# A hybrid decoder step on one core: output projection by tokens, routing by chunks, first expert gathered alone

## The chip, the core and the metric

The program runs on one core of a Trainium2 chip. The core has TensorE (PE, matrix products into the banks of PSUM), VectorE (DVE), ScalarE (ACT), GpSimd (POOL), SyncE (SP, here only a queue of transfers) and 16 DMA engines. A matrix product has a stationary operand, loaded first, and a moving one, streamed past it; in fp32 each product shows as two records in the trace. The metric is the device time of one execution in microseconds (us); lower is better.

## The reference

The step handles 256 prompt tokens and 8 sample tokens of 1024 features, all fp32.

```
xn   = rms_norm(h, norm_mix);  q, k, v, u = split(xn @ w_in)
attn = window_attention(q, k, v)               # 512 features
ssm  = s5(u)                                   # 512 features
mixed = concat(rms_norm(attn, norm_attn_out), rms_norm(ssm, norm_ssm_out))
h = h + mixed @ w_out                          # (264, 1024) x (1024, 1024)
hn = rms_norm(h, norm_ffn)
logits = hn @ w_router + b_router              # 32 experts
gates  = softmax over the top 4 logits
for e in range(32):                            # w_up 1024 x 2048, w_down 1024 x 1024
    act = swiglu(hn @ w_up[e] + b_up[e]);  acc += gates[:, e] * (act @ w_down[e] + b_down[e])
h = h + acc
h = h + sigmoid(rms_norm(h, norm_ple) @ w_ple_gate) * (p @ w_ple_proj)
y = rms_norm(h, norm_final)
```

## The kernel before

The tokens are held in three chunks (`CHUNKS`): two of 128 prompt tokens (0 and 1) and one of 8 sample tokens (2). The first stage does input projection, state-space scan and attention. It ends with the gated products of the scan (line 767), small state transposes and the one-column product of line 725. The stage that the change touches begins behind line 725 and ends where the first expert's up product begins (line 926).

**Projection and norms.** The two norms over the halves of the mix are applied to the inputs of the output projection. The projection (line 804) computes features by tokens: 8 blocks of 128 features, each 8 products with a block of `w_out` stationary and 264 tokens moving. ScalarE copies each block, TensorE turns it back to tokens (line 794), VectorE adds it to `x_tok` (line 1610). When all chunks are summed, ScalarE takes squares and roots (lines 1233, 1099), VectorE scales the rows into `n_tok` (line 1318), TensorE turns them (line 815) and VectorE applies the norm's weights while it copies (line 1616).

**Routing.** The logits of all tokens are one product of 32 by 264 (line 822), turned back (line 832). VectorE chooses the four best (lines 1632 to 1641), builds the masks and the gates (lines 1648 to 1656); the counts of tokens per expert are short products over the masks (lines 850 to 853); line 1660 makes each token's rank in its expert, and line 1674 the selection matrices of four experts. The eight blocks of `p @ w_ple_proj` (`embedding`, line 841) stand between these steps on TensorE.

**Experts.** An expert has 64 slots. Four experts form a quad. `gather` (line 910) fetches the rows of four experts with 24 products of 256 columns; `up` (lines 921 and 926) adds the bias and multiplies 64 slots by `w_up`; VectorE and ScalarE make the activation; line 933 turns it, `down` (line 943) multiplies by `w_down`, and `combine` (line 869) scatters the outputs back. Inside a quad, the next quad's gather stands behind the fourth expert's up product. An expert with more than 64 tokens is visited again after the 32 (here one visit); its gather (line 1003) is 24 products of 64 columns.

**Weights.** `ring_up` has 8 slots of 1 MB and `ring_dn` has 4 pairs of 1 MB: together one expert. SyncE issues transfers in order (lines 397 and 404): the 8 up slots of the next expert, each once the present expert's products have read that slot (`up_free`), then the 4 down slots, each once the present expert's down products have read it (`dn_free`). `w_out` lies in `ring_dn` at first, so the first expert's down weights wait for the projection (`mix_ps`). The bias table `b_up` is loaded from ScalarE's queue (line 1252), behind ScalarE's copies of the embedding blocks (line 1247), and the first `up` waits for it (`ld_bup`).

## Time and profile before

| | us |
|---|---|
| three runs: lowest, median, highest | 1312.22, 1314.96, 1316.99 |
| the profiled execution | 1311.35 |
| its span | 1309.6 |
| TensorE busy in the span | 1174.1 (90%) |
| VectorE, ScalarE, GpSimd busy | 353.8, 171.9, 95.4 |

The span runs from the first to the last instruction of the profiled execution. The granted clock is a share of TensorE's 2.4 GHz, so 0.50 means 1.2 GHz. The DMA engines moved 438.56 MB, at 335 GB/s over the span.

### The profile page before, as it was taken

What the parts mean: (1) busy time and instruction counts of PE and PEld (TensorE: products, weight loads), DVE (VectorE), ACT (ScalarE), POOL (GpSimd) and SP (SyncE); (2) the same over time, 40 slices, a digit from 0 to 9 for tenths busy, and PEclk for the clock granted to TensorE, in tenths of its full rate; (3) what the DMA queues carried; (4) which work ended last, traced back from release to release, by engine and by line L of the source; (5) the groups of instructions that cost most, each with busy time, mean ns of one, the idle gap of its engine ahead of it and who ended that gap; (6) DMA issues with size and microseconds to landing.
All of it is one profiled execution on the core that took longest, in us unless ns stands there. A gap on an engine that the chain in (4) does not pass through costs nothing.

```text
span 1309.6 us, 14918 instructions
## 1 busy us (share of the span) xinstructions
PE 1174.1 (90%) x5551; PEld 546.2 (42%) x5551; DVE 353.8 (27%) x693; ACT 171.9 (13%) x330; POOL 95.4 (7%) x211
## 2 busy tenths in 40 slices
PE   3997888999999999999899998999998999999875
PEld 2754566533433343334334333433343343334264
DVE  6799823212111111121211111111212111111133
ACT  2113322110011001010100100100011001100022
POOL 4674400000000000000000000000000000000000
PEclk9997889998999999999999999999999999997988
DMA  8413033299999999999999999999999999999600
GB/s 298 148 40 158 11 131 129 79 418 418 417 394 417 418 416 417 417 417 419 418 418 417 419 418 418 417 417 417 417 418 419 417 419 416 419 416 417 279 1 34
DMA packets 89189, 438.56 MB, mean 335 GB/s; under 512 B 13632, under 2 KB 16832, under 8 KB 55344
## 3 DMA queue, kind: packets, MB, share of 16 engines
q1 hardware_dynamic: 88528, 437.60, 82.2%
q8 instruction: 25, 0.41, 0.1%
q10 hardware_dynamic: 624, 0.45, 0.1%
q14 instruction: 12, 0.10, 0.0%
HBM read 436.65 MB, written 2.41 MB: 335 GB/s over the span
## 4 chain that ended last, share of the span: by engine, by line
PE 64%; DMA 12%; DVE 10%; SPq 7%; ACT 4%; issue 3%; ACTq 0%; DVEq 0%
PE ps L926 24%; PE ps L943 14%; DMA ring_up<-in_w_up_dram 11%; PE ps L910 7%; SPq L397 4%; SPq L404 3%; PE ps L804 2%; PE ps L1065 2%; PE ps L518 2%; PE ps L921 2%; PE ps L933 1%; ACT region L1258 1%; PE ps L598 1%; PE ps L869 1%; DVE region L1720 1%
## 5 line engine op out<-in xcount | busy, mean ns | idle before, releaser
L926 PE MATMUL ps<-ring_up,region 128*64 128x512 f32 x2112 | 463.5, 594 | 5.5 <-DMA ring_up<-in_w_up_dram 5.4
L926 PEld LDWEIGHTS ps<-ring_up,region 128*64 128x64 f32 x2112 | 147.3, 137 | 319.4 <-issue 296.9
L943 PE MATMUL ps<-ring_dn,region 128*64 128x512 f32 x1056 | 242.1, 612 | 22.7 <-ACT region L1258 22.7
L1716 DVE TENSOR_SCALAR region<-ps 128x512 f32<-128x512 f32 x33 | 22.8, 692 | 718.4 <-PE ps L926 718.4
L943 PEld LDWEIGHTS ps<-ring_dn,region 128*64 128x64 f32 x1056 | 74.7, 140 | 169.1 <-issue 138.3
L910 PE MATMUL ps<-region,n_tok 128*128 128x256 f32 (+1 forms) x384 | 95.8, 394 | 0.0
L1256 ACT ACTIVATE region<-region 128x512 f32<-128x512 f32 x33 | 20.8, 631 | 497.8 <-DVE region L1716 497.8
L869 PE MATMUL ps<-region 128*128 128x264 f32 (+1 forms) x272 | 69.4, 399 | 15.0 <-DVE fb L1711 12.4
L485 POOL COPY region<-kst 128x64 f32 (+1 forms) x33 | 7.9, 239 | 1020.5 <-PE ps L926 956.0
L910 PEld LDWEIGHTS ps<-region,n_tok 128*128 128x128 f32 (+1 forms) x384 | 67.3, 188 | 31.2 <-issue 24.2
L1268 ACT ACTIVATE region<-ps 64x512 f32<-64x512 f32 x66 | 39.1, 592 | 245.8 <-PE ps L943 245.4
L869 PEld LDWEIGHTS ps<-region 128*128 128x128 f32 (+1 forms) x272 | 48.7, 189 | 44.5 <-issue 20.0
L1711 DVE TENSOR_TENSOR fb<-fb,ps 128x528 f32<-128x528 f32 x68 | 45.7, 700 | 34.2 <-PE ps L869 33.6
L1258 ACT ACTIVATE region<-ps 128x512 f32<-128x512 f32 x33 | 19.7, 597 | 163.6 <-PE ps L933 163.6
L933 PE MATMUL ps<-kst,region 128*128 128x128 f32 x132 | 21.9, 291 | 18.5 <-DVE region L1723 18.5
L921 PE MATMUL ps<-region 32*64 32x512 f32 x264 | 35.9, 612 | 2.3 <-DVE region L1698 0.9
L1698 DVE TENSOR_TENSOR region<-ps,vecs 128x512 f32<-128x512 f32 x32 | 20.6, 686 | 62.3 <-PE ps L910 62.3
L804 PE MATMUL ps<-fb,ring_dn 128*128 128x264 f32 x128 | 31.2, 408 | 1.9 <-DVE fb L1524 1.9
L518 PE MATMUL ps<-fa,ring_up 128*128 128x264 f32 x96 | 25.3, 424 | 6.2 <-issue 6.2
L1065 PE MATMUL ps<-fb,ring_up 128*128 128x264 f32 x128 | 28.9, 387 | 0.3 <-DVE fb L1799 0.3
L804 PEld LDWEIGHTS ps<-fb,ring_dn 128*128 128x128 f32 x128 | 25.8, 203 | 6.8 <-issue 2.1
L933 PEld LDWEIGHTS ps<-kst,region 128*128 128x128 f32 x132 | 15.1, 145 | 29.2 <-DVE region L1723 14.5
(347 smaller groups left out, 823.5 us busy)
## 6 DMA issues: line engine op xcount, KB each, us to landing
ring_up<-in_w_up_dram SPq DMA_DIRECT2D x264, 1024.0 KB, 19.1
ring_dn<-in_w_down_dram SPq DMA_DIRECT2D x132, 1024.0 KB, 17.9
ring_up<-in_w_in_dram SPq DMA_DIRECT2D x4, 1280.0 KB, 10.5
ring_dn<-in_w_out_dram SPq DMA_DIRECT2D x1, 4096.0 KB, 25.4
ring_up<-in_w_ple_gate_dram SPq DMA_DIRECT2D x4, 1024.0 KB, 11.5
x_tok<-in_x_prompt_dram SPq DMA_DIRECT2D x2, 512.0 KB
ring_up<-in_w_glu_dram SPq DMA_DIRECT2D x1, 1024.0 KB, 15.3
region<-in_w_ple_proj_dram SPq DMA_DIRECT2D x1, 1024.0 KB
```

Source lines behind the costliest of these rows:

```text
L397: sp.dma_start(ring_up[:, k], up_w[bass.ds(e, 1), k].rearrange("e p n -> (e p) n")).then_inc(up_in[k], 16)
L404: sp.dma_start(ring_dn[:, 2 * s:2 * s + 2], dn_w[bass.ds(e, 1), s].rearrange("e p k n -> (e p) k n")).then_inc(dn_in[s], 16)
L518: m = mm(bank(b, T), lhs(k), fa[:, k, :], start=(k == 0), stop=(k == KD - 1))
L804: m = mm(bank(o % 4, T), w_out[:, k, o * P:(o + 1) * P], fb[:, k, :], start=(k == 0), stop=(k == KD - 1))
L869: m = mm(bank(MOE_B[j] + h, T), outputs[rows_, k * P:(k + 1) * P], weights[rows_, 0:T], start=True, stop=True)
L910: m = mm(ps[:, SLOT_B[k // 2], odd * QC:(odd + 1) * QC], n_tok[0:nt, c, k * P:(k + 1) * P], sel[0:nt, c].rearrange("p a s -> p (a s)"), st ...
L921: mm(ps[64 * q:64 * q + 64, HID_B + half, :], one_hot[NE * half:NE * half + NE], b_up[NE * half:NE * half + NE, q * 512:(q + 1) * 512], st ...
L926: m = mm(ps[64 * (q % 2):64 * (q % 2) + 64, HID_B + q // 2, :], xe[:, k, slots], ring_up[:, k, q * 512:(q + 1) * 512], start=False, stop=( ...
L933: m = tr(ps[:, TURN_B, j * P:(j + 1) * P], act_v[:, j * P:(j + 1) * P], ident)
L943: m = mm(ps[64 * half:64 * half + 64, OUT_B, :], act_t[:, f % 4, 64 * (f // 4):64 * (f // 4) + 64], ring_dn[:, f, 512 * half:512 * half + ...
L1065: m = mm(bank(b_, T), w_gate[:, k, o * P:(o + 1) * P], fb[:, k, :], start=(k == 0), stop=(k == KD - 1))
L1711: V.tensor_tensor(acc, acc, out, ALU.add).then_inc(Z["cmb_read"], 1)
```

## The change

The projection now takes a chunk of tokens as the stationary operand and 512 features as the moving one, and its result is in token order at once. For chunks 0 and 1 the attention half and the scan half are separate sums in PSUM; VectorE adds the first as it is and the second times the scan norm's factor per token (`ssm_r`). The weights of those norms are multiplied into `w_out` by ScalarE beforehand (8 instructions, during the attention stage), and the weights of the next norm into `router`. The 8 sample tokens use 32 columns of TensorE per product, four products beside each other, whose four parts are summed by one more product. Each chunk is turned, routed, chosen and masked as soon as it is summed, in the order 0, 2, 1; the router multiplies the rows that are not yet normalised and the factor per token is applied to the logits. The counts are made chunk by chunk between embedding blocks. The first expert is gathered alone; its up product follows, and the other three experts of the first quad are gathered behind it. The output biases of that quad move behind its first down product.

```diff
+PP_BANK = (0, 1, 2, 3, 6, 5, 2, 3)
+ATT_O, SSM_O, NB_O = 5, 0, 2
+W_ROWS = 32
 P_BANK = ((5, 6), (5, 7))
...
-                        sp.wait_ge(Z["mix_ps"], KD)
+                        sp.wait_ge(Z["mix_ps"], 7 if s < 2 else 9)
...
+            pe.wait_ge(Z["w_out_g"], KD)
+
+            def mixed(c, k0, b0):
+
+                for half in range(2):
+                    for k in range(k0, k0 + 4):
+                        m = mm(bank(b0 + half), fb[:, k, c * P:(c + 1) * P], w_out[:, k, half * 512:half * 512 + 512],
+                               start=(k == k0), stop=(k == k0 + 3))
+                    m.then_inc(Z["mix_ps"], 1)
+                    yield half
+
...
+            list(mixed(0, 0, ATT_O))
+
...
+            pe.wait_ge(Z["ssm_sq"], KM)
...
+            list(mixed(0, 4, SSM_O))
...
+                for k0 in (0, 4):
+                    for j in range(4):
+                        m = mm(ps[32 * j:32 * j + 32, NB_O + half, :], fb[:, k0 + j, T - W_ROWS:T],
+                               w_out[:, k0 + j, half * 512:half * 512 + 512], start=(k0 == 0), stop=(k0 == 4))
+            m.then_inc(Z["mix_ps"], 1)
...
+            pe.wait_ge(Z["back_add"], 3)
+            turned(0, (0,))
+            pe.wait_ge(Z["back_add"], 4)
+            pe.wait_ge(Z["ssm_root"], 1)
+            turned(0, (1,))
+
+            for half in mixed(1, 0, ATT_O):
+                if half == 0:
+                    pe.wait_ge(Z["norm_sb"], 6 + 2)
+                    route(0, range(KD))
+                    pe.wait_ge(Z["raw_sb"], 1)
+                    for h in range(2):
+                        m = mm(ps[0:NB, NB_O + h, :], kst[:, K_NTH + W_ROWS - NB:K_NTH + W_ROWS], s_raw[:, h],
+                               start=True, stop=True)
+                    m.then_inc(Z["back_ps"], 1)
+            for half in mixed(1, 4, SSM_O):
+                if half == 0:
+                    pe.wait_ge(Z["back_add"], 7)
+                    turned(2, range(2))
...
+            pe.wait_ge(Z["back_add"], 8)
+            turned(1, (0,))
+            pe.wait_ge(Z["norm_sb"], 6 + 3)
+            route(2, range(KD))
+            pe.wait_ge(Z["back_add"], 9)
+            turned(1, (1,))
+            pe.wait_ge(Z["norm_sb"], 6 + 4)
+            route(1, range(4))
+            pe.wait_ge(Z["norm_sb"], 6 + 5)
+            route(1, range(4, KD))
 
...
             pe.wait_ge(Z["mask_sb"], 1)
+            count_masks(0, ())
+            embedding(range(2))
+            pe.wait_ge(Z["mask_sb"], 2)
+            count_masks(2, (0,))
+            embedding(range(2, 4))
+            pe.wait_ge(Z["mask_sb"], 3)
+            count_masks(1, (0, 2))
             for c, (t0, nt) in enumerate(CHUNKS):
-                for k in range(c):
-                    mm(ps[:, 5, c * NE:(c + 1) * NE], ones, mask[:, k, :], start=(k == 0), stop=False)
-                mm(ps[:, 5, c * NE:(c + 1) * NE], tri[0:nt, :], mask[0:nt, c, :], start=(c == 0), stop=True)
+                m = mm(ps[:, 4, 3 * NE:4 * NE], ones[0:nt, :], mask[0:nt, c, :], start=(c == 0), stop=(c == 2))
+            m.then_inc(Z["cnt_ps"], 1)
+            embedding(range(4, 6))
+            pe.wait_ge(Z["mask_sb"], 4)
             for c, (t0, nt) in enumerate(CHUNKS):
-                m = mm(ps[:, 5, 3 * NE:4 * NE], ones[0:nt, :], mask[0:nt, c, :], start=(c == 0), stop=(c == 2))
-            m.then_inc(Z["cnt_ps"], 1)
-            for c, (t0, nt) in enumerate(CHUNKS):
-                m = tr(ps[0:NE, 3, t0:t0 + nt], gate[0:nt, c, 0:NE], ident[0:nt, 0:nt])
+                m = tr(ps[0:NE, 7, t0:t0 + nt], gate[0:nt, c, 0:NE], ident[0:nt, 0:nt])
             m.then_inc(Z["gtr_ps"], 1)
-
-            embedding(range(6, KD))
 
 
...
+            def gather_slots(q, half, first, width):
+
+                for odd, (c, (t0, nt)), b in itertools.product(range(2), enumerate(CHUNKS), range(2)):
+                    k = 4 * half + 2 * b + odd
+                    m = mm(ps[:, (4, 5, 6, 7)[k // 2] if first else SLOT_B[k // 2], odd * width:(odd + 1) * width],
+                           n_tok[0:nt, c, k * P:(k + 1) * P],
+                           sel[0:nt, c, first:].rearrange("p a s -> p (a s)"), start=(c == 0), stop=(c == 2))
+                    if odd == 1 and c == 2:
+                        m.then_inc(Z["xg_ps"], 1)
+
...
+            def gather_one():
+
+                for k in range(KD):
+                    for c, (t0, nt) in enumerate(CHUNKS):
+                        m = mm(ps[:, 4, k * C:(k + 1) * C], n_tok[0:nt, c, k * P:(k + 1) * P], sel[0:nt, c, 0],
+                               start=(c == 0), stop=(c == 2))
+                m.then_inc(Z["xg_ps"], 1)
...
+            def gather_first():
+
+                pe.wait_ge(Z["sel_rdy"], 2)
+                pe.wait_ge(Z["by_expert_sb"], 1)
+                pe.wait_ge(Z["pp_sb"], 6)
                 for half in range(2):
...
+                    gather_slots(0, half, 1, QC - C)
...
+                pe.wait_ge(Z["xe_rdy"], 1 if place == "first" else 4 * q + 5)
                 if place == "first":
                     pe.wait_ge(ld_bup, 32)
+                    pe.wait_ge(Z["pp_sb"], 2)
 
                 up(t, slice(0, C))
                 if place == "first":
-                    output_biases(range(2))
+                    gather_first()
+                    pe.wait_ge(Z["pp_sb"], KD)
                 else:
                     combine_pair(pa - 1, 1, range(2))
                 turn_activations(t)
                 down(t)
                 turn_selection(pa)
+                if place == "first":
+                    pe.wait_ge(Z["xe_rdy"], 5)
+                    output_biases(range(2))
 
                 up(t + 1, slice(C, 2 * C))
...
+            gather_one()
+            embedding(range(6, KD))
             quad(0, "first")
...
+            def scale_w_out(ks):
+
+                for k in ks:
+                    f(w_out[:, k], w_out[:, k], ACT.Copy, scale=vecs[:, V_OUT + k:V_OUT + k + 1]
+                      ).then_inc(Z["w_out_g"], 1)
...
+                nt = CHUNKS[c][1]
                 f(top[0:nt, c, 16:20], top[0:nt, c, 0:4], ACT.Exp, bias=top[0:nt, c, 12:13],
                   accum_out=top[0:nt, c, 20:21]).then_inc(Z["w_exp"], 1)
...
+                if o == 5:
+                    act.wait_ge(Z["gtr_ps"], 1)
+                    f(gates_t[0:NE, 0:T], ps[0:NE, 7, 0:T], ACT.Copy).then_inc(Z["by_expert_sb"], 1)
...
+            V.engine_nop().then_inc(Z["region_free"], 1)
+            for half in range(2):
+                turned(0, half, half + 1)
+            inverse_root(0, 0)
+            add_attention(1, 0, 6)
+            choose(0, 0)
+            dve.wait_ge(Z["back_ps"], 1)
+            add_attention(1, 1, 7)
+            V.tensor_tensor(x_tok[0:NB, 2].rearrange("p (h n) -> p h n", h=2),
+                            x_tok[0:NB, 2].rearrange("p (h n) -> p h n", h=2), ps[0:NB, NB_O:NB_O + 2, :], ALU.add
+                            ).then_inc(Z["back_add"], 1)
+            turned(2, 0, 3)
+            inverse_root(2, 1)
+            add_ssm(1, 0, 8, 5)
+            turned(1, 0, 4)
+            choose(2, 1)
+            add_ssm(1, 1, 9, 6)
+            turned(1, 1, 5)
+            inverse_root(1, 2)
+            choose(1, 2)
```

Three places of the order show the moves. The first is TensorE's row between the counts and the first up product, before (L853 counts, L856 gates turned, L841 embedding, L910 gather of four, L921 bias of the first up product):

```order
L853 MATMUL ps<-region,kst 128x32 x3
L856 MATMUL ps<-kst,gate 32x128 x2
L856 MATMUL ps<-kst,gate 32x8
L841 MATMUL ps<-region 128x264 [waits pp_sb]
L841 MATMUL ps<-region 128x264
L841 MATMUL ps<-region 128x264 [waits pp_sb]
L841 MATMUL ps<-region 128x264
L910 MATMUL ps<-region,n_tok 128x256 [waits sel_rdy]
L910 MATMUL ps<-region,n_tok 128x256 x11
L910 MATMUL ps<-region,n_tok 128x256 [waits pp_sb]
L910 MATMUL ps<-region,n_tok 128x256 x11
L921 MATMUL ps<-region 64x512 [waits hot_rdy,ld_bup,xe_rdy]
```

and in the changed kernel (L908 gates turned, L970 gather of one expert, L830 embedding, L987 bias of the first up product):

```order
L908 MATMUL ps<-kst,gate 32x128 [waits mask_sb]
L908 MATMUL ps<-kst,gate 32x128
L908 MATMUL ps<-kst,gate 32x8
L970 MATMUL ps<-region,n_tok 128x64 [waits norm_scaled,sel_rdy]
L970 MATMUL ps<-region,n_tok 128x64 x23
L830 MATMUL ps<-region 128x264 [waits pp_sb]
L830 MATMUL ps<-region 128x264
L830 MATMUL ps<-region 128x264 [waits pp_sb]
L830 MATMUL ps<-region 128x264
L987 MATMUL ps<-region 64x512 [waits pp_sb,hot_rdy,ld_bup,xe_rdy]
L987 MATMUL ps<-region 64x512 x3
```

The gather has 64 moving columns in place of 256, and the last two embedding blocks, which stood ahead of the gather, now stand behind it.

The second is TensorE behind the first up product, before (L869 output biases, L933 activation turned, L943 down product, L952 selection turned, L921 the second expert's bias):

```order
L869 MATMUL ps<-region,b_down 128x264 [waits by_expert_sb]
L869 MATMUL ps<-region,b_down 128x264 x3
L933 MATMUL ps<-kst,region 128x128 [waits act_rdy]
L933 MATMUL ps<-kst,region 128x128 x3
L943 MATMUL ps<-ring_dn,region 64x512 [waits dn_in0,dn_sb,at_sb]
L943 MATMUL ps<-ring_dn,region 64x512 x3
```

and in the changed kernel (L952 is here the gather of the other three experts, L999 the turned activation, L1009 the down product):

```order
L952 MATMUL ps<-region,n_tok 128x192 [waits pp_sb,by_expert_sb,sel_rdy]
L952 MATMUL ps<-region,n_tok 128x192 x23
L999 MATMUL ps<-kst,region 128x128 [waits act_rdy,pp_sb]
L999 MATMUL ps<-kst,region 128x128 x3
L1009 MATMUL ps<-ring_dn,region 64x512 [waits dn_in0,dn_sb,at_sb]
L1009 MATMUL ps<-ring_dn,region 64x512 x3
```

A gather of 192 columns stands where the output biases stood. These are behind the down product now (L1018 selection turned, L919 output biases, L987 the second expert's bias):

```order
L1018 MATMUL ps<-kst,region 128x128 [waits selg_rdy]
L1018 MATMUL ps<-kst,region 128x128
L1018 MATMUL ps<-kst,region 128x8
L919 MATMUL ps<-region,b_down 128x264 [waits by_expert_sb,xe_rdy]
L919 MATMUL ps<-region,b_down 128x264 x3
L987 MATMUL ps<-region 64x512 [waits hot_rdy]
L987 MATMUL ps<-region 64x512 x3
```

The biases wait there for the gathered rows (`xe_rdy`) too.

The third is ScalarE's queue ahead of the experts, before (L1247 copies of the embedding blocks, L1249 the gates, L1252 the load of `b_up`):

```order
L1243 ACT_TABLE_LOAD
L1243 ACTIVATE top<-top 128x4 [waits topv]
L1243 ACTIVATE top<-top 128x4
L1243 ACTIVATE top<-top 8x4
L1247 ACTIVATE fa<-ps 128x264 [waits pp_ps] x8
L1249 ACTIVATE region<-ps 32x264 [waits gtr_ps]
L1252 DMA region<-in_b_up_dram 32x1024 [waits hot_rdy]
L1252 DMA region<-in_b_up_dram 32x1024
L1271 UNCONDITIONAL_BRANCH
```

and in the changed kernel (L1349 the copies, L1352 the gates, L1355 the load):

```order
L1345 ACTIVATE top<-top 128x4 [waits topv]
L1345 ACTIVATE top<-top 8x4 [waits topv]
L1345 ACTIVATE top<-top 128x4 [waits topv]
L1349 ACTIVATE fa<-ps 128x264 [waits pp_ps] x6
L1352 ACTIVATE region<-ps 32x264 [waits gtr_ps]
L1349 ACTIVATE fa<-ps 128x264 [waits pp_ps] x2
L1355 DMA region<-in_b_up_dram 32x1024 [waits hot_rdy]
L1355 DMA region<-in_b_up_dram 32x1024
```

The load stays behind the eighth copy, whose product now stands behind the first gather.

## Rows read from the trace of the kernel before

**Rows 1.** The page, part 2: bytes moved by the DMA engines per slice.

```profile
GB/s 298 148 40 158 11 131 129 79 418 418 417 394 417 418 416 417 417 417 419 418 418 417 419 418 418 417 417 417 417 418 419 417 419 416 419 416 417 279 1 34
```

**Rows 2.** Stretches: length, busy us (records) by engine, granted clock, DMA share, GB/s.

```profile
366.00:370.00 4.00, 4.00 (x22) 1.35 (x20) 0.00 (x0) 0.00 (x0) 0.00 (x0) 1.00 0.79 252
...
480.00:600.00 120.00, 112.98 (x528) 45.25 (x528) 22.02 (x34) 12.31 (x20) 0.96 (x4) 1.00 1.02 418
```

**Rows 3.** Chain of waits of the whole span, in order of time.

```profile
372.68 13.91 PE ps L926 x64
...
490.21 13.91 PE ps L926 x64
...
677.65 24.88 DMA ring_up<-in_w_up_dram
```

**Rows 4.** Timeline of the SyncE queue: start, length, instructions.

```profile
254.65 12.33 SPq L397 DMA_DIRECT2D ring_up<-in_w_up_dram  x8
...
366.69 5.52 SPq L404 DMA_DIRECT2D ring_dn<-in_w_down_dram  x4
```

**Rows 5.** Timeline of TensorE at both ends of the stage.

```profile
171.03 0.27 PE L725 MATMUL ps<-small,kst 64*64 64x1 f32 x2
...
251.50 1.09 PE L921 MATMUL ps<-region 32*64 32x512 f32 x8 [0.95 <-DVE region L1698]
```

**Rows 6.** Timeline of TensorE in the first two experts.

```profile
252.52 13.95 PE L926 MATMUL ps<-ring_up,region 128*64 128x512 f32 x64
...
266.40 2.04 PE L869 MATMUL ps<-region,b_down 32*128 32x264 f32 x8
...
270.66 7.09 PE L943 MATMUL ps<-ring_dn,region 128*64 128x512 f32 x32 [0.69 <-ACT region L1258]
...
279.21 13.95 PE L926 MATMUL ps<-ring_up,region 128*64 128x512 f32 x64
...
297.88 9.46 PE L943 MATMUL ps<-ring_dn,region 128*64 128x512 f32 x32 [0.69 <-ACT region L1258]
```

**Rows 7.** Timeline of TensorE: transposes, embedding products, gather of four.

```profile
202.26 1.04 PE L794 MATMUL ps<-kst,fa 128*128 128x128 f32 x8
...
236.78 2.05 PE L841 MATMUL ps<-region 128*128 128x264 f32 x8
...
238.66 11.89 PE L910 MATMUL ps<-region,n_tok 128*128 128x256 f32 x48
```

**Rows 8.** TensorE's timeline at the gather of a single expert.

```profile
1186.50 10.58 PE L1003 MATMUL ps<-region,n_tok 128*128 128x64 f32 x48
```

**Rows 9.** Stretches inside that gather.

```profile
1186.50:1190.00 3.50, 3.50 (x25) 3.03 (x23) 2.67 (x4) 0.63 (x1) 0.24 (x1) 1.00 1.02 408
1190.00:1193.00 3.00, 3.00 (x13) 2.61 (x12) 0.00 (x0) 0.00 (x0) 0.00 (x0) 0.53 1.03 414
```

**Rows 10.** Timeline of VectorE: residual sums and the choice for the samples.

```profile
202.90 2.06 DVE L1610 TENSOR_TENSOR x_tok<-x_tok,ps 128x512 f32<-128x512 f32 x3 [22.81 <-PE ps L794]
...
228.45 0.18 DVE L1632 TENSOR_TENSOR region<-ps,router_b 8x32 f32<-8x32 f32 x1
...
229.22 0.16 DVE L1641 CAST top<-top_i 8x8 f32<-8x8 uint32 x1
...
232.02 0.28 DVE L1648 TENSOR_TENSOR pick<-kst,top 8x128 f32<-8x128 f32 x1
...
232.33 0.37 DVE L1649 TENSOR_REDUCE region<-pick 8x32 f32<-8x128 f32 x1
```

**Rows 11.** ScalarE's queue, then the DMA view: kilobytes, us to landing.

```profile
238.87 0.33 ACTq L1252 DMA_DIRECT2D region<-in_b_up_dram  x1
...
region<-in_b_up_dram ACTq DMA_DIRECT2D x2, 128.0 KB, 2.6
```

**Rows 12.** Stretches with a lower granted clock in the stage.

```profile
178.00:185.00 7.00, 6.50 (x19) 5.25 (x20) 2.04 (x6) 0.34 (x1) 0.00 (x0) 0.63 0.34 129
...
217.00:222.00 5.00, 4.02 (x24) 3.77 (x24) 4.91 (x11) 0.04 (x1) 0.00 (x0) 0.66 1.03 417
```

388 lines of the change are left out of this document (205 added, 183 removed).

## The prediction

> **What bounds the kernel now.** I read the page's slices first. From the ninth slice on the DMA engines move 418 GB/s in nearly every slice to the thirty-seventh; one early slice has 394 [rows 1]. In the middle of the experts TensorE is busy 112.98 of 120 us at full clock beside a DMA share of 1.02 [rows 2]. So two resources are nearly level, and the next question is which of them ends last, and where. A quad of experts is 48 MB of weights (4 x 12 x 1.0486 = 50.33 MB), which at 418 GB/s is 120.4 us. TensorE's quad, from one fourth up product to the next, is 490.21 - 372.68 = 117.5 us [rows 3]. DMA is the slower by 2.9 us per quad, and in the chain of waits the first stay at a weight transfer comes at 677.65 [rows 3]. From some point on the stream of weights sets the end; before that point TensorE does.
>
> The point can be read from SyncE's queue. The stream for the second expert starts at 254.65, just behind the first up product, and the fourth set of down weights is issued at 366.69 [rows 4]. It had to wait for the down product behind the second quad's gather, and there the stream has its one hole: 366 to 370 shows 252 GB/s [rows 2], that is (418 - 252) x 4 / 418 = 1.6 us of nothing. Behind it the rate is 418 to the end. An issue that finds the queue empty is set by TensorE alone. So all of TensorE's path from the start to 366.69 counts fully, and behind it nothing of TensorE's counts while DMA stays the slower. An earlier start of the stream is worth nothing by itself: it only makes the hole longer.
>
> The sum is therefore the time that TensorE's path to that issue gains or loses. It has two parts: the stage from the end of line 725 (171.03 + 0.27 = 171.3) to the first up product at 252.52 [rows 5, 6], and the first quad. The stage took 81.2 us.
>
> **The stage, in prices at full clock.** A product of 512 moving columns with 128 stationary ones isn't in the trace. Line 926 has 32 products of 512 columns on half the width, two beside each other, in 13.95 us, so 0.87 us for each pair [rows 6]; the dear side is twice a 264-column product, 2 x 2.05 / 4 = 1.03 [rows 7]. I take 0.87, since it is the same moving width.
> - 32 such products for chunks 0 and 1: 27.9 us (up to 33.0).
> - Samples, 16 products of 32 stationary columns, four beside each other: 16 x 0.87 / 4 = 3.5; with only two at a time, as line 926 shows, 7.0. I take 3.5, since line 921 runs four products of 512 columns on parts of the array in 1.09 us [rows 5]. Then 2 products to sum the parts: 1.7.
> - 34 transposes and the like (24 of `x_tok`, 6 of the embedding input, 3 of the gates, 1 of the sample outputs) at 1.04 / 8 = 0.13 [rows 7]: 4.4.
> - 45 short products with a 128-wide stationary operand (24 router, 12 squares, 9 counts), 90 records. The gather of one expert at line 1003 shows 25 records in its first 3.5 us at clock 1.00 [rows 9], 0.14 each: 12.6.
> - 6 embedding blocks at 2.05 / 2 [rows 7]: 6.1.
>
> That is 56.2 us of TensorE. The waits: ScalarE's scaling of `w_out` lies in the attention stage and the squares, roots and row scalings of chunk 0 beside chunk 1's products, so I cost them at nothing. One wait isn't covered: VectorE chooses for chunk 2 before it adds chunk 1's last half, and TensorE has nothing ready meanwhile. What is queued behind the choice on VectorE is that sum, the copy of the turned half and chunk 1's own choice, and TensorE's last transposes and router products wait for them. The choice is (229.22 + 0.16 - 228.45) + (232.33 + 0.37 - 232.02) = 1.6 us, the sum 0.7 (2.06 for three) [rows 10]: 2.4 with the hand-overs. Chunk 1's choice and the gates lie beside the embedding blocks. So the first gather starts at 171.3 + 56.2 + 2.4 = 229.9, against 238.66 before [rows 7].
>
> The gather of one expert is 48 records at 0.14 = 6.7 us, not a quarter of the 11.89 of four [rows 7]: it is bound by stationary loads, not by columns. Two embedding blocks follow, 2.05: 238.7. There a new wait comes. `b_up` is asked for behind ScalarE's eighth copy, whose product now stands behind the gather; before, the load was issued at 238.87 and landed 2.6 later [rows 11], under the gather. Now it is bare: 0.4 for the second issue and 2.6, 3.0 us: 241.7. The bias product takes 1.0 (251.50 to 252.52) [rows 5, 6]. The first up product starts at 242.7, that is **-9.8 us**.
>
> **The first quad.** Between up and down product stood 270.66 - 266.40 = 4.26 us [rows 6], biases and activation. Now the other three experts are gathered there: 48 records of 192 columns. The nearest rows are 11.89 / 48 = 0.25 for 256 columns and 0.14 for 64 [rows 7, 9]; 6.7 to 11.9 us, I take 9.4 by columns. It hides the activation; its turning (4 transposes, 0.5) and copying (the wait of 0.69 in the row at 270.66 [rows 6]) stay, 1.2. So 10.6 in place of 4.26: +6.3. The biases, 2.04 [rows 6], then stand bare behind the down product: +2.0. **+8.3 us** together. DMA isn't short in this time: the second expert's up weights have landed long before they are used, and its down transfers, now issued later, leave a hole that TensorE doesn't feel.
>
> Without a word on the clock the balance is -9.8 + 8.3 = **-1.5 us**.
>
> **The clock.** The stage of before had two stretches below full clock, 0.63 over 7 us and 0.66 over 5 us [rows 12]. At half speed for a part of them, they cost 7 x 0.37 + 5 x 0.34 = 4.3 us. My prices hold none of it, so the gain above already counts these falls as gone. The new stage has its own candidates. Line 1003 took 10.58 us for what is 6.7 at full clock, since the clock fell to 0.53 inside it [rows 8, 9], though TensorE was busy all of 1190 to 1193. The first gather is the same instruction by instruction: **+3.9 us**, my choice; the ends are 0 and about 9 (below). The Trainium skill ("TensorE: Matmul & The Clock Gate", Part 1) says that the clock follows how busy the array is and that idle time throttles it. By that rule a gather without a gap would keep its clock, and the result would be the -1.5 alone, 1313.5; the rows of the late gather speak against it.
>
> **The forecast.** -1.5 + 3.9 = +2.4 us. On the profiled execution, 1311.35, that is 1313.8; the three runs have their median 3.6 above it, at 1314.96, and on that it is **1317.4 us**, +0.2%. About 0.3%, 3.9 us, is what a measurement of this kernel can tell from no change. A large regrouping that moves the time little: the stream starts 6 us earlier and the gain goes back inside the first quad.
>
> **The rivals.**
> *Slower by the clock.* The stretch of chunk 1's turns and router products is short records and a wait of 2.4 us, like the 217 to 222 of before, which cost 1.7 [rows 12]; and the wait for `b_up` follows the slow gather directly, so the up product may start at half clock. A down product that began so took 9.46 in place of 7.09 [rows 6], 2.4 more. That gives +2.4 + 1.7 + 2.4 = +6.5: 1321.5. It decides from the point where the falls cost over 5.4 us in all (-1.5 + 5.4 = 3.9). For it: the new stage has less moving work per record. Against it: in its 81 us the old stage had only the two stretches [rows 12]. Chance 0.34, with dearer sample products or 512-column products in it (+3.5, +5.1).
> *Faster, no fall.* The clock stays up in the gather, the gather of three is bound by loads (6.7, so -2.7), and the fall that cost the second expert's down product 2.4 us before [rows 6] isn't met: -1.5 - 2.7 - 2.4 = -6.6, 1308.4. Chance 0.16.
> *Faster, the start of the stream decides.* If the hole at 366 were no hole of TensorE's, the whole -9.8 would come through: 1305.2. The 418 before and after the hole and the empty queue at it speak against. Chance 0.10.
> *The regrouping doesn't shorten the stage.* Should waits between the engines, one per chunk and step, take what the sum saves, the first up product stands where it stood and the quad's +8.3 is bare: 1323.3. This lies in the slower case.
>
> The Trainium skill ("TensorEngine Tiling (Array Packing)", Available Configurations) has four independent tiles of 128 rows by 32 columns. By it the samples take the 3.5; the trace shows no such product, only pairs, which would give 7.0 and 1320.9.
>
> **Range and chances.** Forecast 0.40, slower 0.34, faster 0.16 + 0.10 = 0.26. Nothing in the forecast case leaves 0.3%, so these are the chances of same, slower and faster. The range reaches from the no-fall rival, 1308.4, to the slower one with one dear product price on top, 1321.5 + 3.5 = 1325.0. The forecast's own range is 1313.5 to 1318.8.
>
> **What would show it.** In the changed profile: TensorE's first up product near 246.6 (242.7 and 3.9); a bare wait of 3 us for `b_up` ahead of it; about 10.6 us from up to down product in the first expert; a hole of some 5 us in the transfers behind the second expert's up weights; and the first up product of the second quad (372.68 before) later or earlier by just what the total moves. If that up product moves by something else than the total, the reading of the bound is wrong. If the first gather takes under 8 us the clock term is wrong; if the gather of three takes under 8 or over 11, the second term.

## The result, and the profile after

The changed kernel takes 1321.28 us (median of 13 runs, 1313.63 to 1327.36) against 1314.55 us for the kernel before (13 runs, 1310.38 to 1316.99). The ratio is 1.0051 with a 95% interval of 1.003 to 1.0072: slower by half a per cent. That lies inside the range (1308.4 to 1325.0), 3.9 us above the forecast of 1317.4, and on the number of the rival "slower by the clock" (1321.5). So what came true is not the forecast's own case, a change within 0.3% with a range from 1313.5 to 1318.8, which had the chance of 0.40, but the slower one, which had 0.34. The profiled execution of the changed kernel took 1315.86 us with a span of 1314.1, against 1311.35 and 1309.6 before: +4.5.

The timeline of TensorE from the stage to the second expert comes first (start, length, line, what it waited for), with a blank of a few rows at each "...".

```profile
168.97 0.27 PE L729 MATMUL ps<-small,kst 64*64 64x1 f32 x2
169.18 7.13 PE L789 MATMUL ps<-ring_dn,fb 128*128 128x512 f32 x16
...
180.12 8.80 PE L789 MATMUL ps<-ring_dn,fb 128*128 128x512 f32 x16
188.84 3.64 PE L860 MATMUL ps<-ring_dn,fb 128*32 128x512 f32 x32
...
215.23 0.66 PE L801 MATMUL ps<-kst,x_tok 128*128 128x128 f32 x4 [2.48 <-DVE x_tok L1721]
...
217.97 3.54 PE L830 MATMUL ps<-region 128*128 128x264 f32 x8
...
227.79 10.73 PE L970 MATMUL ps<-region,n_tok 128*128 128x64 f32 x48
238.46 3.55 PE L830 MATMUL ps<-region 128*128 128x264 f32 x8
244.95 1.98 PE L987 MATMUL ps<-region 32*64 32x512 f32 x8 [2.94 <-issue]
246.86 16.37 PE L992 MATMUL ps<-ring_up,region 128*64 128x512 f32 x64
263.16 9.43 PE L952 MATMUL ps<-region,n_tok 128*128 128x192 f32 x48
...
273.86 7.09 PE L1009 MATMUL ps<-ring_dn,region 128*64 128x512 f32 x32 [0.69 <-ACT region L1361]
...
281.33 2.02 PE L919 MATMUL ps<-region,b_down 32*128 32x264 f32 x8
```

These answer to [rows 5 to 7]. The first up product stands at 246.86 in place of 252.52, and it takes 16.37 us in place of 13.95. Ahead of it stand the slow gather of one expert (10.73) and the bare wait for `b_up` (2.94). Behind it the gather of three (9.43) lies between up and down product, and the biases (2.02) behind the down product.

SyncE's queue, which answers to [rows 4] (the first and the eighth set it issues in the experts):

```profile
250.73 13.01 SPq L401 DMA_DIRECT2D ring_up<-in_w_up_dram  x8
...
370.64 5.52 SPq L408 DMA_DIRECT2D ring_dn<-in_w_down_dram  x4
```

The stream for the second expert starts 3.9 us earlier (254.65 before), and the fourth down set is issued 3.95 us later (366.69 before). The chain of waits, which answers to [rows 3]:

```profile
376.63 13.91 PE ps L992 x64
...
495.86 13.91 PE ps L992 x64
...
802.39 25.50 DMA ring_up<-in_w_up_dram
```

The second quad's first up product moved by the same 3.95 us (372.68 before), while the total of the profiled executions moved by 4.5. Its first stay at a weight transfer comes 125 us later than before (677.65). A late TensorE doesn't explain that: in the profile of four experts at once (below), where the same issue is 7.0 us earlier than before, this stay comes at 790.54. Why it moves is open.

The stretches, with length, busy time by engine, granted clock, DMA share and GB/s, answer to [rows 12] and [rows 2]:

```profile
230.00:234.00 4.00, 4.00 (x21) 3.44 (x19) 0.00 (x0) 0.00 (x0) 0.00 (x0) 0.66 0.00 0
234.00:240.00 6.00, 6.00 (x21) 4.98 (x21) 1.16 (x2) 0.00 (x0) 0.00 (x0) 0.50 0.00 0
240.00:246.00 6.00, 3.06 (x14) 1.61 (x12) 0.00 (x0) 2.06 (x3) 0.00 (x0) 0.78 0.12 44
246.00:252.00 6.00, 6.00 (x22) 1.57 (x16) 0.00 (x0) 0.00 (x0) 0.00 (x0) 0.52 0.06 11
...
272.00:274.00 2.00, 1.31 (x10) 0.85 (x10) 1.02 (x2) 0.60 (x1) 0.00 (x0) 1.00 0.39 164
274.00:276.00 2.00, 2.00 (x10) 0.64 (x11) 0.00 (x0) 0.00 (x0) 0.00 (x0) 1.00 0.00 0
276.00:278.00 2.00, 2.00 (x12) 0.72 (x10) 0.00 (x0) 0.00 (x0) 0.00 (x0) 1.00 0.49 61
```

TensorE is busy in every microsecond of 230 to 240, and from inside the gather the granted clock is 0.50, that is 1.2 of 2.4 GHz. It comes back inside the embedding blocks: it is 0.62 over 240 to 242, 1.00 over 242 to 244, in the wait, and 0.50 again over 246 to 250. The last three rows are the hole in the stream: (6 x 418 - 2 x (164 + 0 + 61)) / 418 = 4.9 us.

### The profile page after: what moved, and what is told of

It reads as the page before. It is cut to its first block, busy times and chain, and to the rows that moved or that the text cites. A ratio compares the mean times of both kernels' runs of the same rounds, so it can differ in the third digit from the quotient of the medians.

```text
span 1314.1 us, 15016 instructions
## 1 busy us (share of the span) xinstructions
PE 1186.3 (90%) x5592; PEld 543.4 (41%) x5592; DVE 350.0 (27%) x697; ACT 181.9 (14%) x334; POOL 95.0 (7%) x211
## 4 chain that ended last, share of the span: by engine, by line
PE 74%; DVE 9%; DMA 6%; SPq 4%; issue 3%; ACT 3%; DVEq 0%; ACTq 0%
PE ps L992 30%; PE ps L1009 17%; PE ps L952 7%; DMA ring_up<-in_w_up_dram 6%; SPq L401 2%; PE ps L789 2%; PE ps L987 2%; PE ps L1135 2%; PE ps L522 2%; PE ps L970 2%; PE ps L919 2%; PE ps L999 1%; ACT region L1361 1%; PE ps L610 1%; DVE region L1882 1%
## 5 line engine op out<-in xcount | busy, mean ns | idle before, releaser
L1009 PE MATMUL ps<-ring_dn,region 128*64 128x512 f32 x1056 | 242.7, 614 | 22.6 <-ACT region L1361 22.6
L1009 PEld LDWEIGHTS ps<-ring_dn,region 128*64 128x64 f32 x1056 | 74.9, 140 | 169.3 <-issue 138.7
L952 PE MATMUL ps<-region,n_tok 128*128 128x256 f32 (+3 forms) x384 | 93.4, 388 | 0.0
L919 PE MATMUL ps<-region 128*128 128x264 f32 (+1 forms) x272 | 69.4, 399 | 15.0 <-DVE fb L1873 12.4
L952 PEld LDWEIGHTS ps<-region,n_tok 128*128 128x128 f32 (+1 forms) x384 | 66.3, 188 | 30.4 <-issue 24.3
L919 PEld LDWEIGHTS ps<-region 128*128 128x128 f32 (+1 forms) x272 | 48.7, 189 | 44.5 <-issue 20.0
L987 PE MATMUL ps<-region 32*64 32x512 f32 x264 | 36.8, 627 | 4.2 <-issue 2.9
L999 PE MATMUL ps<-kst,region 128*128 128x128 f32 x132 | 21.4, 286 | 17.7 <-DVE region L1885 17.7
L789 PE MATMUL ps<-ring_dn,fb 128*128 128x512 f32 x64 | 30.4, 627 | 0.0
L999 PEld LDWEIGHTS ps<-kst,region 128*128 128x128 f32 x132 | 14.8, 142 | 28.1 <-issue 13.8
L1135 PEld LDWEIGHTS ps<-fb,ring_up 128*128 128x128 f32 x128 | 24.2, 190 | 4.5 <-DVE fb L1964 0.5
## 6 DMA issues: line engine op xcount, KB each, us to landing
ring_up<-in_w_in_dram SPq DMA_DIRECT2D x4, 1280.0 KB, 10.6
```

The costliest lines, as they stand in the source:

```text
L789: m = mm(bank(b0 + half), fb[:, k, c * P:(c + 1) * P], w_out[:, k, half * 512:half * 512 + 512], start=(k == k0), stop=(k == k0 + 3))
L919: m = mm(bank(MOE_B[j] + h, T), outputs[rows_, k * P:(k + 1) * P], weights[rows_, 0:T], start=True, stop=True)
L952: m = mm(ps[:, (4, 5, 6, 7)[k // 2] if first else SLOT_B[k // 2], odd * width:(odd + 1) * width], n_tok[0:nt, c, k * P:(k + 1) * P], sel[0 ...
L987: mm(ps[64 * q:64 * q + 64, HID_B + half, :], one_hot[NE * half:NE * half + NE], b_up[NE * half:NE * half + NE, q * 512:(q + 1) * 512], st ...
L999: m = tr(ps[:, TURN_B, j * P:(j + 1) * P], act_v[:, j * P:(j + 1) * P], ident)
L1009: m = mm(ps[64 * half:64 * half + 64, OUT_B, :], act_t[:, f % 4, 64 * (f // 4):64 * (f // 4) + 64], ring_dn[:, f, 512 * half:512 * half + ...
```

## The experiments

Theory: the first quad pays for gathering the first expert alone, partly by its place (+8.3 us between up product and next up product) and partly by the clock, which falls in a gather of 64-column products; the projection and routing by chunks are a gain. Rivals: the regrouped stage itself is no gain; the start of the stream decides; the clock falls for another reason than these products.

All ratios are to the kernel before on the same chip, with the 95% interval. The timings were made in four groups, in which the kernel before had 1315.5, 1316.39, 1313.66 and 1314.24 us.

**Four experts gathered at once**, the rest of the change kept.

```
-            gather_one()
             embedding(range(6, KD))
+            gather_slots(0, 0, 0, QC)
+            gather_slots(0, 1, 0, QC, 2)
 ...
-                    gather_first()
+                    output_biases(range(2))
```

> The changed kernel with the new projection and routing kept, but the first quad's four experts gathered at once behind the embedding blocks, and the output biases back between the first up and down product. Theory: the first up product starts near 243.4 in the profile's time in place of 246.9 (gather from 229.8, 11.9 us, 0.7 for the copy, 1.0 for the bias product), the first quad loses its 8.3 us again and the up product its slow 2.4, so 12 to 14 us less than the changed kernel and 6 to 8 less than the kernel before: about 1307.5 us. Rival (the start of the weight stream decides): only the 3.5 us of the start, about 1318. Rival (the new routing is itself what costs): no faster than the kernel before, 1314.5 or more.

Measured: 1309.3 us (12 runs), 0.9957 [0.9936, 0.9978], faster than the changed kernel and than the one before. TensorE's timeline:

```profile
227.95 2.05 PE L830 MATMUL ps<-region 128*128 128x264 f32 x8
229.83 11.88 PE L952 MATMUL ps<-region,n_tok 128*128 128x256 f32 x48
242.67 1.09 PE L987 MATMUL ps<-region 32*64 32x512 f32 x8 [0.95 <-DVE region L1944]
243.68 13.95 PE L992 MATMUL ps<-ring_up,region 128*64 128x512 f32 x64
```

and its stretches through gather and up product:

```profile
234.00:240.00 6.00, 6.00 (x26) 4.24 (x25) 1.29 (x2) 0.00 (x0) 0.00 (x0) 1.00 0.00 0
240.00:246.00 6.00, 5.05 (x28) 1.99 (x28) 1.75 (x3) 0.00 (x0) 0.00 (x0) 1.00 0.00 0
```

The gather of all four, with four times the columns, is only 1.15 us longer than that of one was, at clock 1.00 throughout. So the first up product comes 3.2 us *earlier* (243.68 for 246.86) although four experts stand ahead of it, and the fourth down set is issued at 359.68, 11.0 us ahead of the changed kernel's and 7.0 ahead of before's. The medians follow it (6.2 us below before); the profiled execution's total lies only 1.8 below, since the stretch from its last down product to the end took 80.5 us and not 75.9. The regrouped stage is a gain; it was the first expert alone that spent it.

**The first expert alone, in the kernel before**, with nothing else of the change.

```
-            embedding(range(6, KD))
 ...
-                    output_biases(range(2))
+                    gather_first()
 ...
+                    output_biases(range(2))
 ...
-            gather(0)
 ...
+            gather_one()
+            embedding(range(6, KD))
```

> The kernel before with only the first expert gathered alone (the other three behind its up product, the biases behind its down product, two embedding blocks behind the gather, b_up behind their copies); projection and routing as before. Theory: gather starts at 236.6, takes 10.7, embedding blocks 2 to 3.5, b_up 3, bias 1 to 2, so the first up product starts 1 to 4 us later than before (252.5), the quad is 8.3 longer, up to 2.4 for the clock: 10 to 14 us slower than the kernel before, 1325 to 1329. Rival (the start of the stream decides): 1 to 4 us slower, 1316 to 1318.

Measured: 1329.75 us (5 runs), 1.0103 [1.0089, 1.0118]. TensorE's timeline:

```profile
239.19 13.14 PE L918 MATMUL ps<-region,n_tok 128*128 128x64 f32 x48 [0.78 <-DVE region L1690]
252.26 3.89 PE L841 MATMUL ps<-region 128*128 128x264 f32 x8
...
260.29 15.45 PE L939 MATMUL ps<-ring_up,region 128*64 128x512 f32 x64
```

The narrow gather takes 13.14 us, more than the 11.89 of four [rows 7], nearly all of it at half clock. The fourth down set goes out at 382.90, 16.2 us later than before's, 2.1 of it by a later start of the stage. The time rises by 14.2 (1329.75 - 1315.5), just above the 10 to 14 expected. The two parts of the change are worth -0.4% and +1.0% by themselves.

**`b_up` asked for earlier**, right behind the gates' copy on ScalarE, in the changed kernel.

```
                     f(gates_t[0:NE, 0:T], ps[0:NE, 7, 0:T], ACT.Copy).then_inc(Z["by_expert_sb"], 1)
-            act.wait_ge(Z["hot_rdy"], 1)
-            for half in range(2):
-                act.dma_start(b_up[...], A["b_up"][...]).then_inc(ld_bup, 16)
+                    act.wait_ge(Z["hot_rdy"], 1)
+                    for half in range(2):
+                        act.dma_start(b_up[...], A["b_up"][...]).then_inc(ld_bup, 16)
```

> The changed kernel with one edit: ScalarE asks for b_up right behind its sixth embedding copy and the gates, not behind the eighth. Theory (TensorE's path up to the fourth set of down transfers sets the end, and the bare wait of 2.94 us ahead of the first up product is on it): 3 us less than the changed kernel, and up to 3 more if the clock is back sooner because TensorE stands still no longer, so some 1315 to 1318 us on a changed median of 1321. Rival (the wait is covered by something else, or the clock falls further because nothing interrupts the slow stretch): under 1 us.

Measured: 1315.13 us (12 runs, spread from 1307.18 to 1322.62), 0.9998 [0.9969, 1.0027]. TensorE's timeline:

```profile
230.19 10.85 PE L970 MATMUL ps<-region,n_tok 128*128 128x64 f32 x48
240.97 3.89 PE L830 MATMUL ps<-region 128*128 128x264 f32 x8
244.79 1.99 PE L987 MATMUL ps<-region 32*64 32x512 f32 x8
246.71 15.83 PE L992 MATMUL ps<-ring_up,region 128*64 128x512 f32 x64
```

The wait is gone. From the gather's start to the first up product it is 16.52 us in place of 19.07, so 2.55 of the 2.94 are won. The clock doesn't come back for that: bias and embedding blocks are as slow as with the wait, and the up product nearly so (15.83 us for 16.37). The gain in the ratios, 1.0051 to 0.9998, is 0.53%, about 7 us, and with both intervals somewhere from 0.17 to 0.9%; 2.55 us is 0.19%, so the wait is worth something and more than that isn't shown.

**The stream started later**: SyncE holds the second expert's first up weights until four slots of the ring are free, in the changed kernel.

```
-                        sp.wait_ge(Z["up_free"], t * UP + (k + 1 - UP))
+                        sp.wait_ge(Z["up_free"], max(k + 1, 4) if late else t * UP + (k + 1 - UP))
 ...
+            expert(1, 1, late=True)
```

> The changed kernel with one edit: the first four up transfers of the second expert are held until the first up product has read four slots in place of one, two, three and four, so that the stream starts 5.2 us later. Theory: the stream then only fills the hole of 4.5 us ahead of the second expert's down weights, TensorE waits for nothing, and the time is that of the changed kernel within 1 us. Rival (the start of the stream decides): 5 us slower, 1326.

Measured: 1322.17 us (12 runs), 1.0045 [1.003, 1.0059], the changed kernel's own number. SyncE's queue:

```profile
265.21 7.20 SPq L401 DMA_DIRECT2D ring_up<-in_w_up_dram  x8
```

It starts 9.0 us behind the first up product (256.18) and not 3.9. From that product to the issue of the fourth down set it is still 379.39 - 256.18 = 123.2 us (123.8 in the changed kernel). The product itself stands 9.3 us later than in the changed kernel's profile: 2.6 by a later start of the stage, and nearly all of the rest by longer falls of the clock inside it, which are taken up below. Five microseconds of stream at the start are worth nothing; that rival is out.

**The gather of one, twice as wide.** All but three of its 48 instructions stream the same 64 columns twice, the second copy written over by the next product.

```
-                        m = mm(ps[:, 4, k * C:(k + 1) * C], n_tok[...], sel[0:nt, c, 0],
+                        w = 2 if k < KD - 1 else 1
+                        m = mm(ps[:, 4, k * C:(k + w) * C], n_tok[...],
+                               sel[0:nt, c, 0:1].to_broadcast([nt, w, C]),
```

> The changed kernel with the gather of the first expert alone twice as wide: each of its products but the last three streams the same 64 columns of the choice twice (128 columns), the second copy written over by the next product. Same 48 instructions, same operands, same place, no wait changed; only the columns per instruction differ. If the granted clock fell because the products are narrow (10.73 us for 6.7 at full clock, clock .50 from 232 to 240), it now stays up: the 48 products take between 6.7 and 9.4 us (the latter is the 192-column gather), the embedding behind them 2.05 in place of 3.55, the bias 1.1 in place of 1.98 and the first up product 13.95 in place of 16.37, so up to 1.3 to 4.0 plus 4.8 us less: 1312.5 to 1315.2 us against 1321.3. Rival: it falls because of what came before the gather (the waits at 212 to 218 and the fall at 218) and the products' width is indifferent: the gather takes 10.7 us or more, and the time is 1321 us or above (up to 1324 if 128 columns at half clock cost more than 64).

Measured: 1315.48 us (12 runs), 0.9995 [0.9973, 1.0017]. TensorE's timeline:

```profile
234.08 8.40 PE L971 MATMUL ps<-region,n_tok 128*128 128x128 f32 x48
242.41 2.05 PE L830 MATMUL ps<-region 128*128 128x264 f32 x8
247.49 1.96 PE L989 MATMUL ps<-region 32*64 32x512 f32 x8 [3.03 <-issue]
249.38 16.43 PE L994 MATMUL ps<-ring_up,region 128*64 128x512 f32 x64
```

and its stretches, the gather first, then the start of the up product:

```profile
234.00:242.00 8.00, 8.00 (x48) 6.28 (x47) 0.00 (x0) 0.57 (x2) 0.00 (x0) 1.00 0.00 0
...
248.00:250.00 2.00, 2.00 (x10) 0.29 (x4) 0.00 (x0) 0.00 (x0) 0.00 (x0) 0.50 0.00 0
```

Twice the work is 2.3 us shorter, and the embedding blocks behind it 1.5 shorter: the clock is 1.00 all through. Nothing else differs, so it fell for the 64 columns per instruction and not for what came before. The gain of 0.56% in the ratios isn't all won here: the late gather of the further visit has become wide too (below). But the up product is as slow as before, since the clock now falls behind the 3.03 us wait. The clock was 1.00 over the whole of 242 to 246. A first up product at half clock has two causes, each enough by itself: the narrow gather (with `b_up` early, where the clock never came back) or the wait (with wide products). In the changed kernel's own profile the clock was back at 1.00 in the wait before it fell again, so there the wait was the nearer of the two.

**VectorE's order**: it adds and turns chunk 1's last half before it chooses for the samples, in the changed kernel.

```
-            choose(2, 1)
             add_ssm(1, 1, 9, 6)
             turned(1, 1, 5)
+            choose(2, 1)
```

> The changed kernel with one edit: VectorE adds and turns the last state-space half of chunk 1 before it chooses the experts of the eight samples. Step 'wait of 2.4 us for the choice' of the prediction: it was counted as on TensorE's path to the gather. If so the gather of one starts 1.6 us earlier after the stage's start (57.0 in place of 58.6 us behind the sample norm) and the median is 1319.7 us. If the wait only moves to a later instruction of VectorE's, 58.6 us and 1321.3.

Measured: 1318.17 us (12 runs), 1.0018 [0.9995, 1.0041]. The wait that the prediction put at 2.4 us:

```profile
220.56 0.66 PE L801 MATMUL ps<-kst,x_tok 128*128 128x128 f32 x4 [0.88 <-DVE x_tok L1721]
```

It is 1.6 us shorter, and no other wait up to the first up product grew by more than 0.04 us. The median is 0.3% better, but this interval overlaps that of the changed kernel. The expected start of the gather, 57.0 us behind the sample norm, was missed: it is 61.8 us, and 58.55 in the changed kernel. The profiled execution had longer falls of the clock: 10.14 us for 8.80 in the products at 185, and ahead of the gather two pairs of embedding blocks at half clock (3.87 and 3.89 us) where the changed kernel's had one. So the profiles don't show the swap's gain; that it is 1.6 us is read from its wait alone.

**Four at once, with that order.**

> The kernel that gathers the first four experts at once, with one more edit: VectorE adds the last state-space half of chunk 1 and turns it before it chooses the experts of the eight samples. In the changed kernel TensorE waited 2.48 us there (third turn of squares, 215.23) and VectorE's choice of the eight samples stood 1.6 us (212.83 to 214.44) ahead of the sum it waited for. If that wait is on TensorE's path to the first up product, the first up product comes 1.6 us earlier than in the kernel that gathers four at once, and the median is 1307.7 us against 1309.3. Rival: the wait only moves, to the choices of the eight samples (TensorE's one-hot and count products then wait for VectorE instead), and the time stays at 1309.3 us within 1 us. Rival on the clock: a shorter wait keeps the granted clock up in the embedding blocks behind it (3.54 for 2.05 us in the changed kernel), worth up to 1.5 us more: 1306.2 us.

Measured: 1304.29 us (6 runs, 1301.24 to 1308.63), 0.9906 [0.9878, 0.9933]. That is 3.4 us below the 1307.7 expected. The wait is 0.88 us in this profile too, but its first up product stands 75.9 us behind the sample norm, and without the swap 74.2, again with more embedding blocks at half clock.

**The first expert alone, with all three mendings**: `b_up` early, wide products, VectorE's order.

> The changed kernel with the three edits that each helped it put together: b_up asked behind the gates (first up product 2.6 us earlier behind the gather's start), the gather of the first expert in 128-column products (3.8 us earlier, clock 1.00 through it) and VectorE's sum ahead of its choice (wait of 0.88 in place of 2.48 us). The first expert is still gathered alone. If the three add up, the stretch from the gather's start to the first up product is 8.40 + 2.05 + 1.09 = 11.5 to 12 us (19.07 in the changed kernel), and the median is 1321.3 - 2.6 - 3.8 - 1.6 - 2.4 (first up product at full clock, 13.95 for 16.37) = 1310.9 us. TensorE then still does 8.40 + 9.43 us of gathering where four at once take 11.88, so by this theory it stays about 5.9 us behind the kernel that gathers four at once with the same swap (1304.3 us measured). Rival: gathering one alone costs nothing once the clock is up and the wait gone (the stream's earlier start then decides, SyncE at work from about 11.6 us behind the gather instead of 15): 1304 us, level with the other.

**Four at once with that order, once more**, beside it.

> The kernel that gathers four at once with the swap on VectorE, once more, beside the one above on the same chip. Its first timing (six runs) gave 0.9906 of the kernel before against 0.9957 without the swap, 6.7 us where the wait it takes away is 1.6 us. If the swap is worth 1.6 us, the ratio is now about 0.9944; if 6.7 us, 0.9906 again.

Measured: the three mendings 1301.46 us (6 runs, 1297.24 to 1310.74), 0.9909 [0.9873, 0.9945]; four at once, again, 1305.57 us (6 runs), 0.9938 [0.9913, 0.9963], near the 0.9944 of a swap worth 1.6 us. TensorE's timeline with the three mendings:

```profile
230.19 8.40 PE L971 MATMUL ps<-region,n_tok 128*128 128x128 f32 x48
238.53 2.05 PE L830 MATMUL ps<-region 128*128 128x264 f32 x8
240.50 1.09 PE L989 MATMUL ps<-region 32*64 32x512 f32 x8
241.52 13.95 PE L994 MATMUL ps<-ring_up,region 128*64 128x512 f32 x64
255.40 9.43 PE L952 MATMUL ps<-region,n_tok 128*128 128x192 f32 x48
```

With both causes away the up product has its 13.95 us: 11.33 us from the gather's start to it, where the changed kernel takes 19.07. But my expectation that this kernel would stay 5.9 us behind four at once was wrong. In the profiled executions its fourth down set is still the later one (362.80 against 358.84), and yet the last down product of the experts starts at the same place (1225.75 and 1225.05). Most of the reason stands in the same trace, 950 us later. The function that gathers one expert also serves the further visit at the end, so the wide products are there too:

```profile
1181.98 8.40 PE L971 MATMUL ps<-region,n_tok 128*128 128x128 f32 x48
...
1225.75 8.78 PE L1011 MATMUL ps<-ring_dn,region 128*64 128x512 f32 x32 [0.69 <-ACT region L1363]
```

From the late gather's start to that product it is 43.77 us; in the kernel before it is 1233.68 - 1186.50 = 47.2, and in four at once, again, 45.7. That gave the next test.

**Four at once with the wide late gather**, and VectorE's order.

> Four experts gathered at once with VectorE's new order, and the gather of one expert in 128-column products, which here is used only late, for the further visit (1186.50 us, 10.58 long, in the kernel before). In the two kernels that had the wide gather, the stretch from the late gather to the last down product took 42.2 and 43.8 us, in the kernels with the narrow one 47.2, 45.6 and 45.7. If that is the whole of what these two won behind the fourth down set, this kernel's last down product starts 863 to 864.5 us behind that set's issue, the late gather takes 8.40 us, and the time is 1.9 to 3.5 us below four at once without it: ratio to the kernel before 0.9905 to 0.992 (mean of the two timings without it 0.9922). Rival: DMA sets the end there, so that a shorter gather only waits longer, and nothing changes: 0.9922.

**The three mendings, once more**, beside it.

> The first expert alone with the three mendings, once more, beside four at once, both now with the wide late gather. From the third embedding block to the first up product it is 4.4 us shorter than with four at once, and from there to the fourth down set 5.3 to 6.7 us longer (121.3 against 116.0 and 114.6), so this kernel is 1 to 2.3 us slower than the one above if the fourth down set sets the end. Rival: the better ratio of its first timing (0.9909) beside 0.9938 was real, and it is 2 to 4 us faster even so, which would say that the reading of the bound fails for it.

Measured: four at once with the wide late gather 1301.12 us (6 runs, 1297.45 to 1305.89), **0.9896 [0.987, 0.9921]**, the lowest ratio of all, though four intervals overlap it; the three mendings 1302.16 us (12 runs), 0.9923 [0.9897, 0.9949]. In the first of them:

```profile
1186.72 8.40 PE L971 MATMUL ps<-region,n_tok 128*128 128x128 f32 x48
...
1228.80 8.54 PE L1011 MATMUL ps<-ring_dn,region 128*64 128x512 f32 x32 [0.69 <-ACT region L1362]
```

42.1 us between the two, and 1228.80 - 366.99 = 861.8 us from the fourth down set's issue, where the three profiles of four at once without it had 865.0 to 867.6. DMA's share is 1.02 at the late gather in both kinds, and still its length counts as far as that product. To the end of the execution it isn't shown: from the fourth down set's issue to the end of the span it is 942.1 to 948.0 us in the nine profiles with the narrow late gather and 937.1 to 943.3 in the four with the wide one, since the stretch from the last down product to the end took 75.3 to 80.9 us. Much of that scatter comes from run to run and not from the kernel: the kernel with the three mendings had 76.5 in one profile and 80.0 in the other. And the interval of four at once with the wide late gather overlaps that of the same kernel without it (0.9938). The order of the two kernels timed here is the one the reading of the bound gives, though their intervals overlap too. Adding the swap to four at once changed the ratio by 0.2% in one timing and 0.5% in the other; 1.6 us (0.12%) is what its wait accounts for.

## Why the prediction was right, and where a size was off

**The bound, and the point that sets it: held, within limits.** Over thirteen profiled executions (of eleven kernels) the fourth down set is issued between 358.84 and 382.90 us. The last down product of the experts starts 865.0 to 867.6 us behind it in the nine with the narrow late gather (867.0 before, 867.2 after), and 861.8 to 863.3 in the four with the wide one. 24 us of movement come through whole as far as that product, within 2.6 us; the last stretch adds its own scatter of 5.6. What I had too simple is "behind it nothing of TensorE's counts": the stream ends at the last expert, and the further visit behind it is TensorE's again, with the slow gather that my own rows 8 showed.

**The stage: right in total, by errors that cancel and by luck.** From the sample norm to the gather it is 227.79 - 169.24 = 58.55 us, and 58.6 were forecast. But the full-width products took 7.13 + 8.80 + 3.60 + 7.13 + 3.70 = 30.4 us for 27.9, 1.7 of it by a clock fall at 180 and the rest by a price of 0.89 in place of 0.87, and the embedding blocks 3.54 + 2.05 + 2.05 = 7.6 for 6.1, by a fall at 218. Both falls I had booked as gone. In turn the transposes, short products and the sum of the parts took 58.55 - 30.4 - 3.6 - 2.5 - 7.6 = 14.4 us where I had 4.4 + 12.6 + 1.7 = 18.7: the price of 0.14 per record, taken from a gather, was too dear for them. Chunk 0's 16 router records took 1.87 us, 0.12 each, and the samples' 16 took 0.63, 0.04 each. The samples' projection took 3.64 us for 3.5, so the price of four tiles beside each other held, as the Trainium skill ("TensorEngine Tiling (Array Packing)", Available Configurations) has it; 7.0 was out. (The prediction says in one place that the trace shows only pairs, but its own row of line 921 is four products of 512 columns in 1.09 us.) The wait for the choice was 2.48 for 2.4.

The luck is in which execution was profiled. Three more kernels run the same instructions in the same order on TensorE from the sample norm to that gather, and their profiles have 56.9 us (`b_up` early), 63.2 (the wide gather) and 64.7 (the stream later). In the last of them:

```profile
183.55 9.50 PE L790 MATMUL ps<-ring_dn,fb 128*128 128x512 f32 x16
...
220.28 3.46 PE L811 MATMUL ps<-router,fb 128*128 128x32 f32 x16
...
223.98 3.87 PE L831 MATMUL ps<-region 128*128 128x264 f32 x8
...
228.61 3.89 PE L831 MATMUL ps<-region 128*128 128x264 f32 x8
```

These took 8.80, 2.02, 3.54 and 2.05 us in the changed kernel's profile. The clock falls at the same two places and stays down longer. So the term that the prediction put at nothing, falls inside the new stage, is some 3 us in the changed kernel's profile and some 9 in the last one.

**The gather of one: right.** 10.73 us for 10.6, with the clock at 0.50 from inside it.

**`b_up`: right.** 2.94 us bare for 3.0; taking it away gave 2.55.

**Behind the gather: the mis-sized term.** The prediction put the clock's cost at 3.9 us, in the gather alone. The half clock went on into the embedding blocks (3.55 for 2.05, +1.5), and after it was back in the wait it fell again for the bias product (1.98 for 1.09, +0.9) and the first up product (16.37 for 13.95, +2.4): 4.8 us more, 8.8 in all with the 4.0 of the gather (10.73 for 6.7). The 2.4 I had named in the rival, and the embedding blocks and the bias nowhere. So the first up product came at 246.86 counted from a stage that began 2.05 us earlier than before's: 77.6 us, where the steps gave 75.3 and before had 81.2. That 246.86 stands beside the 246.6 of the prediction is luck: 2.3 us too long and 2.05 early.

**The first quad.** From up to down product it is 273.86 - 263.16 = 10.7 us (10.6), the biases 2.0 bare. From the first up product to the fourth down issue it is 123.78 us against 114.17, +9.6: the 8.3 forecast, +2.4 for the slow up product, less 0.7 since the second expert's down product was met by a milder fall (8.78 for 9.46). With the clock up it is 362.80 - 241.52 = 121.3, +7.1.

**The balance.** In the profiled executions -3.6 in the stage and +9.6 in the quad make +6.0, of which 2.05 came back from an earlier start of the stage. That the change made it earlier isn't shown: the sample norm ends between 169.24 and 174.56 us in the eleven profiles with the changed kernel's first stage, and at 171.30 and 173.43 in the two with before's. The forecast had +2.4; the medians give +6.7. The median of the changed kernel lies 5.4 us above its profiled execution. Its 13 runs have a mean granted clock of 0.957 and the 29 of before in the first group 0.964, the wide gather 0.965 and the three mendings 0.970; within the changed kernel's runs time and clock go against each other (correlation -0.83). So the common execution has more half clock than the profiled one. Some of it very likely lies in the stage, as the profiles with 63.2 and 64.7 us there show; how much lies elsewhere can't be read from one profile a timing.

**The rule on idle time.** The traces show a clock of 0.50 from 232 to 240, with TensorE busy without a gap from 228 on, and 1.00 for the same instructions with twice the columns. They also show the other case: with the wide gather the clock was 1.00 up to the wait of 3.03 us and 0.50 behind it. The Trainium skill ("TensorE: Matmul & The Clock Gate", Part 1) speaks of busy and idle; by it alone, with busy read as the profile counts it, the narrow gather would have kept its clock. The second case agrees with it, the first doesn't. What the chip counts in its place no run here shows.

## What to carry to other kernels

When work is made smaller to get it out of the way, read the clock beside the duration: a gather of one expert cost as much as one of four, and slowed what stood behind it. Price a chain of steps from the clock at which the step ahead ends, not at full clock. And when a change of several parts comes out level or slower, undo them one at a time: here -0.4% and +1.0% lay side by side, and with the small leaks of the bad part mended the whole became a gain (0.9909 and 0.9923). That isn't to say that the bad part became one: the good part alone with two of the three mendings has 0.9896. And compare more than one profiled execution of a kernel before you call a stretch shorter: with the same instructions on TensorE this stage took 56.9 to 64.7 us. A helper that is slow in a place you look at may be slow in another that you don't.

## What the runs showed of the hardware

A gather of 48 records with 128 stationary columns took 8.40, 9.43 and 11.88 us at full clock for 128, 192 and 256 moving columns; for 64 I estimate 6.7 (25 records in 3.50 us at full clock, [rows 9]). It never was: of the fourteen 64-column gathers in the thirteen profiles the five early ones took 10.73 to 13.14 us and the nine late ones 9.16 to 10.78. The seven 128-column ones took 8.40 each. So doubling the columns of each instruction, with half of the result thrown away, saved 0.8 to 4.7 us a time, and more behind it: the down product behind the late gather took 8.46 to 9.77 us with the narrow one and 7.09 or 8.78 with the wide one. A product of 512 columns with 128 stationary ones takes 0.89 us (7.13 / 8) at full clock.
